# Attention of a streaming encoder on one core: all prompt heads first, then all sample batches

## The chip, the cores and the metric

The kernel runs on one core of one Trainium2 chip. The metric is device time in microseconds, lower is better. A core has TensorE (PE; its weight loads are listed as PEld), VectorE (DVE), ScalarE (ACT), GpSimd (POOL) and SyncE (SP), which issues all DMAs here. Each engine runs its own program in order; they meet at semaphores. SBUF is the on-chip memory of 128 partitions, PSUM the banks that matmuls write.

## The reference, cut to what matters

One step of a two-layer encoder, for a prompt of 512 frames (4 tiles of 128) and for 8 sample streams of 16 frames each (together a fifth tile). Layer one is gated linear attention. Layer two is multi-head latent attention with 8 heads; its keys and values come from a latent row c_kv of 256 and a rotary key of 64 per frame:

```
k_nope = ckv @ w_uk            # 8 heads of 128
k = concat([k_nope, krope])    # 192 per head
v = ckv @ w_uv                 # 8 heads of 128
s = einsum('bqhd,bshd->bhqs', q, k) * 192 ** -0.5
s = where(k_chunk <= q_chunk, s, -inf)      # chunks of 64
p = softmax(s)
o = einsum('bhqs,bshd->bqhd', p, v) * silu(gate)
x = x + rmsnorm(o @ w_out)
```

The prompt attends to its own 512 frames. Each sample stream attends to a cache of 512 latent rows (cache_ckv, cache_krope) and to its own 16 frames. Everything is fp32.

## The kernel before

**Numbers as pairs.** Matmul operands are held as pairs of fp32r tiles, hi and lo, and each product is three matmuls (`mm3`). A hi tile is a copy on ScalarE (`copy`), a lo tile the difference on VectorE (`low`), so nearly every result of TensorE passes ScalarE and then VectorE.

**One order for all.** `steps()` writes out one list of steps. `PARTS` says which engines have a part in each. Each engine walks the list and does its parts in that order, after a wait for the engine ahead in `PARTS`; a step without TensorE begins with its first engine. Steps of TensorE use four PSUM banks in turn, and a step waits until the bank's user four steps back has been read (`before_bank`).

**Weights.** A piece of weights is loaded to one of four staging buffers, scaled by a gain on GpSimd where there is one, then copied to a slab in two halves (hi by ScalarE, lo by VectorE). The load of piece n + 4 is issued when VectorE is through with piece n. There are two slabs, a slab is taken again once its last user on TensorE is done.

**Layer two, in order.** gb(s, j): gate columns. cT, qT: latents turned. qr, qrT: rotary queries. For the samples the up-projection is absorbed in the query: qns(p) projects the queries of two heads, wt(p) turns their w_uk by transposes on TensorE, qabs(p) multiplies both. Then the loop of 8 passes, in which pass h does prompt head h and sample batch h:

- qn(h), kh(h): queries and keys of a prompt head; vh: values of two heads.
- S(h, u): scores in two units, VectorE takes maxima, ScalarE exponentials. N(h, u): VectorE scales them by 1/sum. T(h, u): turned on TensorE. O(h), Oh(h): times values, gate, pair.
- ldc(b): SP loads cache_ckv (craw, 512 KB) and cache_krope of a batch, two buffers, freed when cs(b - 2) and cr(b - 2) are done. ct(b), cr(b): both turned by 12 transposes, then pairs. cs(b): GpSimd makes the pair of cn, the cache as values.
- ss(b): scores of a batch; st(b): turned; sv(b): times cn; cx(b): turned into qab, which so uses.

After the loop y("B", s) and ys("B", s) are the four column parts of the output projection for prompt and samples, so and soh the samples' values, yt the last part by tile, oy the store. The same functions with "A" are those of layer one; oT(t) turns its tile t, wo are the weights.

A pass of the loop reads:

```
out += [("S", h, 0), ("S", h, 1), ("N", h, 0), ("N", h, 1)]
out += [("ss", h), ("cs", h)]
out += [("cx", h - 1)]
out += [("qn", h + 1), ("kh", h + 1)]
out += [("T", h, 0), ("T", h, 1), ("st", h)]
load(("hd", h + 2))
out += [("ct", h + 1), ("cr", h + 1)]
out += [("ldc", h + 2)]
out += [("O", h), ("Oh", h)]
out += [("sv", h)]
```

Of the kernel before, what the change touches and what calls it, by code (L numbers as in the profile page):

```python
# [6 lines left out]
P = 128  # L7
# [37 lines left out]
def slabs():  # L45
# [7 lines left out]

    out = {"glr": [[("a_w_in", 0, KD, 2 * HA * DK + 2 * HA * DV, RANK, "a_norm_pre")]]}
# [50 lines left out]
def steps():  # L105
# [18 lines left out]
    for h in range(HA):  # L124
# [40 lines left out]
def project_out(out, load, ph):  # L165
# [5 lines left out]
    else:  # L171

        out += [("y", ph, 0), ("so",), ("soh",)]
# [22 lines left out]
def latent_layer(out, load):  # L196
# [6 lines left out]
    out += [("gb", 3, 0), ("cT", 0), ("cT", 1), ("gb", 3, 1), ("cT", 2), ("cT", 3), ("cT", 4)]  # L203
# [3 lines left out]
    out += [("qr", 0), ("qr", 1), ("gb", 1, 0), ("qrT", 0), ("qr", 2), ("qrT", 1), ("qr", 3), ("qrT", 2), ("qr", 4)]  # L207
    load(("pre", 0))
    out += [("gb", 1, 1)]
    out += [("qrT", 3), ("qns", 0), ("wt", 0)]  # L210
    load(("pre", 1))
    load(("gb", 0))
    out += [("qrT", 4), ("qabs", 0), ("qns", 1), ("wt", 1)]
    load(("pre", 2))
    out += [("gb", 0, 0), ("qabs", 1), ("qns", 2), ("wt", 2), ("ldc", 0), ("ldc", 1), ("gb", 0, 1)]
    load(("pre", 3))
# [5 lines left out]
    for h in range(HB):  # L222
        more = h + 1 < HB
        out += [("S", h, 0), ("S", h, 1), ("N", h, 0), ("N", h, 1)]
        if not more:
            out += [("sv", h - 1)]
        out += [("ss", h), ("cs", h)]
        if h:
            out += [("cx", h - 1)]
        else:  # L230
            out += [("vh", 0)]
        if more:
            out += [("qn", h + 1), ("kh", h + 1)]
        out += [("T", h, 0), ("T", h, 1), ("st", h)]
        if h + 2 < HB:
            load(("hd", h + 2))
        if more:
            out += [("ct", h + 1), ("cr", h + 1)]
            if h + 2 < HB:
                out += [("ldc", h + 2)]  # L240
        else:
            load(("wo", "B", 0))
        out += [("O", h), ("Oh", h)]
        if not more:
            out += [("sv", h)]
        if h + 2 < HB:
            if h % 2:
                out += [("vh", h // 2 + 1)]
        if h + 2 < HB:
            out += [("sv", h)]  # L250
    load("uv")
    out += [("cx", SB - 1), ("ldk",)]
    load(("wo", "B", 1))
# [5 lines left out]
    "och": ("sp",), "ldc": ("sp",), "oy": ("sp",), "keep": ("sp",), "ldk": ("sp",), "yt": ("pe", "act"), "qns": ("pe", "act", "dve"), "xn": ("act", "pool", "dve"), "xT": ("pe", "act", "dve"), "glr": ("pe", "act"),  # L259
# [10 lines left out]
    "wt": ("pe", "act"), "N": ("dve",), "Oh": ("act", "dve"), "cx": ("pe", "act", "dve"), "soh": ("act", "dve"), "kh": ("pe", "act", "dve"), "vh": ("pe", "act", "dve"), "qabs": ("pe", "act", "dve"),  # L270
# [70 lines left out]
def program(nc, dram, outs):  # L341
# [7 lines left out]
    for n in ("a_w_in", "a_w_out", "b_w_in", "b_w_uq", "b_w_out"):  # L349
        w_dram[n] = dram[n][0].rearrange("(k p) n -> p k n", p=P)  # L350
    uq_rope = w_dram["b_w_uq"].rearrange("p k (h n) -> p k h n", n=NOPE + ROPE)

    ctx = ExitStack()
    with ctx:
# [36 lines left out]
        post = sb("post", [P, D])  # L391
        lat_gain = sb("lat_gain", [P, KL])
# [45 lines left out]
        cT = pair("cT", [P, KC, TOK])  # L438
# [8 lines left out]
        wT = pair("wT", [P, 2 * KL])  # L447
        qN_s = pair("qN_s", [P, 2 * P])
# [1161 lines left out]
```

## Time and profile before

| | us |
|---|---|
| median of 3 runs | 748.53 |
| lowest, highest | 747.96, 754.56 |
| profiled execution | 748.36 |
| its span, first to last instruction | 746.6 |
| mean granted TensorE clock | 0.952 of full |

The rows further down come from that one profiled execution. Times in them count from the start of its span. A granted clock of 1.00 is 2.4 GHz, 0.50 is 1.2 GHz; a mean between them is a mixture. Matmuls overlap, so the time that a step takes on TensorE is read from the start of its first instruction to the start of the next step's, and not from the durations. The letter L with a number is the line in the kernel; L1265 to L1267 are the three matmuls of `mm3`, L767 is `copy`, L979 is `low`. The sign <- after an idle time names what ended it.

### The profile page before, as it was taken

What the parts mean: (1) busy time and instruction counts of PE and PEld (TensorE: products, weight loads), DVE (VectorE), ACT (ScalarE), POOL (GpSimd) and SP (SyncE); (2) the same over time, 40 slices, a digit from 0 to 9 for tenths busy, and PEclk for the clock granted to TensorE, in tenths of its full rate; (3) what the DMA queues carried; (4) which work ended last, traced back from release to release, by engine and by line L of the source; (5) the groups of instructions that cost most, each with busy time, mean ns of one, the idle gap of its engine ahead of it and who ended that gap; (6) DMA issues with size and microseconds to landing.
All of it is one profiled execution on the core that took longest, in us unless ns stands there. A gap on an engine that the chain in (4) does not pass through costs nothing.

```text
span 746.6 us, 12627 instructions
## 1 busy us (share of the span) xinstructions
PE 668.5 (90%) x4954; PEld 632.7 (85%) x4954; DVE 444.0 (59%) x651; ACT 294.9 (39%) x564; POOL 178.8 (24%) x179
## 2 busy tenths in 40 slices
PE   2796897999999977998899999989989999978995
PEld 1666896999999967997899989988878787878995
DVE  4416328467558566226765767536778878785324
ACT  5264423233234133235422422644465565544221
POOL 4500104306117034116342410320202122110004
PEclk9788998999999989999899999898999999999999
DMA  9302303613425254213123410433221111207103
GB/s 305 91 0 58 101 13 104 185 56 112 125 64 169 57 176 142 57 58 137 68 79 88 134 36 6 138 105 100 61 60 60 45 31 58 64 2 278 34 1 141
DMA packets 73261, 67.19 MB, mean 90 GB/s; under 512 B 13154, under 2 KB 69730, under 8 KB 73075
## 3 DMA queue, kind: packets, MB, share of 16 engines
q1 hardware_dynamic: 73202, 66.39, 28.8%
q8 instruction: 40, 0.66, 0.4%
q14 instruction: 19, 0.15, 0.1%
HBM read 55.60 MB, written 10.78 MB: 89 GB/s over the span
## 4 chain that ended last, share of the span: by engine, by line
PE 61%; DVE 22%; ACT 8%; issue 5%; POOL 2%; DMA 0%; SPq 0%; DVEq 0%; ACTq 0%; POOLq 0%
PE bank L1265 19%; PE bank L1266 19%; PE bank L1267 19%; DVE slab_lo L979 4%; DVE pT_lo L979 2%; ACT prob L937 1%; DVE oT_lo L979 1%; DVE hat_lo L979 1%; PE bank L1305 1%; DVE sT_lo L979 1%; ACT slab_hi L767 1%; DVE stat L1241 1%; DVE kN_lo L979 1%; DVE stat L1215 1%; PE bank L1457 1%
## 5 line engine op out<-in xcount | busy, mean ns | idle before, releaser
L1265 PE MATMUL bank<-slab_hi,hat_hi 128*128 128x256 f32 (+1 forms) x600 | 173.4, 289 | 15.1 <-DVE hat_lo L979 10.0
L1266 PE MATMUL bank<-slab_lo,hat_hi 128*128 128x256 f32 (+1 forms) x600 | 171.5, 286 | 0.0
L1267 PE MATMUL bank<-slab_hi,hat_lo 128*128 128x256 f32 (+1 forms) x600 | 171.2, 285 | 0.0
L1265 PEld LDWEIGHTS bank<-slab_hi,hat_hi 128*128 128x128 f32 x600 | 118.3, 197 | 17.6 <-DVE hat_lo L979 10.6
L1266 PEld LDWEIGHTS bank<-slab_lo,hat_hi 128*128 128x128 f32 x600 | 118.6, 198 | 0.0
L1267 PEld LDWEIGHTS bank<-slab_hi,hat_lo 128*128 128x128 f32 x600 | 118.4, 197 | 0.0
L979 DVE TENSOR_TENSOR slab_lo<-stage,slab_hi 128x1024 fp32r<-128x1024 f32 (+4 forms) x75 | 91.0, 1213 | 18.5 <-ACT slab_hi L767 16.1
L1265 PE MATMUL bank<-hat_hi,slab_hi 128*128 128x320 f32 (+1 forms) x272 | 86.0, 316 | 1.3 <-DVE slab_lo L979 0.9
L767 ACT ACTIVATE slab_hi<-stage 128x1024 fp32r<-128x1024 f32 (+4 forms) x75 | 74.5, 994 | 28.6 <-issue 14.5
L1266 PE MATMUL bank<-hat_lo,slab_hi 128*128 128x320 f32 (+1 forms) x272 | 85.0, 313 | 0.0
L1267 PE MATMUL bank<-hat_hi,slab_lo 128*128 128x320 f32 (+1 forms) x272 | 84.8, 312 | 0.0
L721 POOL TENSOR_TENSOR stage<-stage,gain_a_norm_pre 128x1024 f32<-128x1024 f32 (+1 forms) x25 | 46.9, 1876 | 39.8 <-DMA stage<-in_a_w_in_dram 38.1
L1265 PEld LDWEIGHTS bank<-hat_hi,slab_hi 128*128 128x128 f32 (+1 forms) x272 | 50.8, 187 | 2.9 <-ACT slab_hi L767 0.7
L1266 PEld LDWEIGHTS bank<-hat_lo,slab_hi 128*128 128x128 f32 (+1 forms) x272 | 50.8, 187 | 0.8
L1267 PEld LDWEIGHTS bank<-hat_hi,slab_lo 128*128 128x128 f32 (+1 forms) x272 | 50.7, 186 | 0.8
L1267 PE MATMUL bank<-slab_hi,oT_lo 128*128 128x256 f32 x160 | 44.6, 279 | 0.0
L747 POOL CAST cn_hi<-craw 128x1024 fp32r<-128x1024 f32 x8 | 8.3, 1039 | 134.9 <-PE bank L1267 134.9
L731 POOL TENSOR_SCALAR stat<-stat 128x1 f32<-128x1 f32 (+1 forms) x8 | 2.4, 306 | 145.1 <-ACT junk L873 128.8
L1265 PE MATMUL bank<-slab_hi,qS 128*128 128x256 f32 x128 | 35.9, 280 | 0.0
L877 ACT ACTIVATE junk<-bank 128x256 bf16<-128x256 f32 x30 | 11.2, 384 | 62.3 <-PE bank L1267 62.3
L1266 PE MATMUL bank<-slab_lo,qS 128*128 128x256 f32 x128 | 35.7, 279 | 0.0
L1305 PE MATMUL bank<-const,rows 128*128 128x128 f32 x120 | 18.1, 308 | 18.1 <-DVE rows L1016 14.8
(320 smaller groups left out, 1598.1 us busy)
## 6 DMA issues: line engine op xcount, KB each, us to landing
stage<-in_a_w_in_dram SPq DMA_DIRECT2D x24, 512.0 KB, 4.7
stage<-in_b_w_in_dram SPq DMA_DIRECT2D x10, 512.0 KB, 4.2
st_s<-in_state_gla_dram SPq DMA_DIRECT2D x4, 1024.0 KB, 6.5
out_dram<-st_s SPq DMA_DIRECT2D x4, 1024.0 KB, 5.2
stage<-in_a_w_out_dram SPq DMA_DIRECT2D x8, 512.0 KB, 4.6
craw<-in_cache_ckv_dram SPq DMA_DIRECT2D x8, 512.0 KB, 4.6
stage<-in_b_w_out_dram SPq DMA_DIRECT2D x8, 512.0 KB, 4.5
stage<-in_b_w_uq_dram SPq DMA_DIRECT2D x16, 192.0 KB, 2.7
```

The source lines that it names most:

```text
L721: last = pool.tensor_tensor(spot(n, i), spot(n, i), over(gain[g][:, k0:k1], cols), MUL)
L747: link(pool.tensor_copy(cn[0][:, :, :], craw[b % 2][:, :, :]))
L767: return act.activation(out, in_, ACT.Copy)
L877: last = act.activation(junk[:, i * 256:(i + 1) * 256], row[:, i * 256:(i + 1) * 256], ACT.Square, accum_out=S1(("y", ph, t), t=s))
L937: last = act.activation(prob[u][:, c0:c0 + i + 1, :], bank[:, j, 0:(i + 1) * P].rearrange("p (s n) -> p s n", n=P), ACT.Exp, scale=SCALE, ...
L979: return dve.tensor_tensor(lo, full, raw(hi), SUB)
L1215: ins = dve.reduce_max(S1(("S", h, u), t=j), bank[:, j, 0:(i + 1) * P], AX.X)
L1241: link(dve.reduce_max(S1(("ss", b)), row[:, 0:TOK], AX.X))
L1265: pe.matmul(out, a[0], b[0], start=first, stop=False)
L1266: pe.matmul(out, a[0], b[1], start=False, stop=False)
L1267: return pe.matmul(out, a[1], b[0], start=False, stop=last)
L1305: last = pe.transpose(row[:, k * P:(k + 1) * P], rows[:, t, k * P:(k + 1) * P], ident)
```

## The change

The sample batches leave the loop of the prompt heads. Heads are done first, with a head's T, S of the next and qn, kh, qabs of the next but one in one pass; batches 0 and 1 are begun in the last two passes; then `samples` does all batches. In detail:

- qn(h) covers prompt and samples (two halves of 320 columns), qns is gone. w_uk comes turned from HBM (an input w_ukT prepared on the host), wt is gone; qabs is per head.
- vh(g, t) sets the values of four heads for a tile, all eight steps ahead of the heads; vN holds all heads.
- The cache is also given turned (ckvT, kropeT, prepared on the host). ldT loads sT_raw, ldR loads sk_raw (both halves of the partitions), ldN loads craw. ct(b) and cr(b) are then only pairs: ct on ScalarE and VectorE, cr on ScalarE and GpSimd, cs on ScalarE and GpSimd. sT_raw lies in the place of sT_lo, sk_raw in that of skL, craw in that of cn_lo, with two of each.
- N(h, u): VectorE takes 1/sum, ScalarE scales.
- y("B", 0) becomes y0(t), tile by tile, between batches; oT of layer one comes ahead of a weight load.

```diff
@@ in steps()
             for t in range(EARLY_GATE, NT):
                 out += [("gl", t), ("oT", t - EARLY_GATE)]
+            out += [("oT", t) for t in range(NT - EARLY_GATE, NT)]
             load(("wo", "A", 1))
-            out += [("oT", t) for t in range(NT - EARLY_GATE, NT)]
@@ in project_out()
-        out += [("y", ph, 0), ("so",), ("soh",)]
+        out += [("so",), ("soh",)]
@@ in latent_layer()
+    load(("uvn", 0))
+    load(("uvn", 1))
+    out += [("gb", 0, 0), ("qrT", 4), ("gb", 0, 1)]
     load(("hd", 0))
-    out += [("qabs", 2), ("ct", 0), ("cr", 0), ("qns", 3), ("wt", 3)]
     load(("hd", 1))
-    out += [("qn", 0), ("kh", 0), ("qabs", 3)]
...
+    out += [("vh", 0, t) for t in range(NP)] + [("vh", 1, 0), ("vh", 1, 1)]
+    load(("hd", 2))
+    out += [("qn", 0), ("kh", 0), ("vh", 1, 2), ("vh", 1, 3), ("qabs", 0)]
+    load(("hd", 3))
+    prompt_heads(out, load)
+    samples(out, load)
+
+
+def prompt_heads(out, load):
+
+    for h in range(-1, HB):
+        if h >= 0:
+            out += [("T", h, 0), ("T", h, 1)]
+        if h + 1 < HB:
+            out += [("S", h + 1, 0), ("S", h + 1, 1), ("N", h + 1, 0), ("N", h + 1, 1)]
         if h + 2 < HB:
+            out += [("qn", h + 2), ("kh", h + 2)]
+        if h >= 0 and h + 4 < HB:
+            load(("hd", h + 4))
+        if h == 4:
             load(("wo", "B", 0))
+        if h == HB - 2:
+            out += [("ct", 0), ("cr", 0), ("ldR", 1), ("ldN", 1)]
+            load("uv")
+        if h == HB - 1:
+            out += [("ct", 1), ("cr", 1), ("ss", 1), ("ldT", 3), ("ldR", 3)]
+        if h >= 0:
+            out += [("O", h), ("Oh", h)]
         if h + 2 < HB:
+            out += [("qabs", h + 2)]
+        if h == 4:
+            out += [("ldT", 0), ("ldR", 0), ("ldN", 0)]
+        if h == HB - 3:
+            out += [("ldT", 1)]
+        if h == HB - 2:
+            out += [("ss", 0), ("ldT", 2), ("ldR", 2), ("cs", 0)]
+
+
+def samples(out, load):
+
+    out += [("cs", 1)]
+    for b in range(SB):
+        out += [("st", b)]
+        if b + 2 < SB:
+            out += [("ct", b + 2), ("cr", b + 2), ("ss", b + 2)]
+            if b + 4 < SB:
+                out += [("ldT", b + 4), ("ldR", b + 4)]
+        if b in (1, 3):
+            out += [("y0", b // 2)]
+        if b:
+            out += [("cx", b - 1)]
+        if b == SB - 1:
+            load(("wo", "B", 1))
+            out += [("y0", 2)]
+        out += [("sv", b)]
+        if b + 2 < SB:
+            out += [("ldN", b + 2), ("cs", b + 2)]
+    out += [("ldk",), ("y0", 3), ("cx", SB - 1)]
@@ in PARTS
+    "N": ("dve", "act"), "ct": ("act", "dve"), "cr": ("act", "pool"), "cs": ("act", "pool"),
...
@@ SyncE
+                elif kind == "ldT":
                     b = step[1]
+                    after(sp, "pe", *(("ss", b - 2) if b > 1 else ("O", (4, 5)[b])))
+                    sp.dma_start(sT_raw[b % 2][:, :, :], dram["ckvT"][b]).then_inc(turned_in[b % 2], 16)
+                elif kind == "ldN":
+                    b = step[1]
+                    after(sp, "pe", *(("sv", b - 2) if b > 1 else ("S", HB - 1, 1) if b else ("O", 4)))
                     sp.dma_start(craw[b % 2][:, :, :], dram["cache_ckv"][b].rearrange("(s p) n -> p s n", p=P)).then_inc(cache_in[b % 2], 16)
@@ GpSimd
+                    last = pool.tensor_tensor(cn_lo[b % 2][:, :, :], craw[b % 2][:, :, :], raw(cn_hi[b % 2][:, :, :]), SUB)
+                elif kind == "cr":
+                    after(pool, "act", *step)
+                    b = step[1]
+                    last = pool.tensor_tensor(skL[b % 2][:, :], sk_raw[b % 2][:, :], raw(skS[b % 2][:, :]), SUB)
@@ ScalarE
+                elif kind == "ct":
+                    b = step[1]
+                    act.wait_ge(turned_in[b % 2], 16 * (b // 2 + 1))
+                    last = copy(sT_hi[b % 2][:, :, :], sT_raw[b % 2][:, :, :])
+                elif kind == "cr":
+                    b = step[1]
+                    act.wait_ge(rotary_in[b % 2], 32 * (b // 2 + 1))
+                    last = copy(skS[b % 2][:, :], sk_raw[b % 2][:, :])
+                elif kind == "cs":
+                    b = step[1]
+                    act.wait_ge(cache_in[b % 2], 16 * (b // 2 + 1))
+                    last = copy(cn_hi[b % 2][:, :, :], craw[b % 2][:, :, :])
@@ VectorE
+                elif kind == "ct":
+                    b = step[1]
+                    last = low(sT_lo[b % 2][:, :, :], sT_raw[b % 2][:, :, :], sT_hi[b % 2][:, :, :])
@@ TensorE, step ss
+                    after(pe, "dve", "ct", b)
+                    after(pe, "pool", "cr", b)
+                    after(pe, "dve", "qabs", HB - 1)
```

## Rows read from the trace of the kernel before

**Rows 1.** The page: busy us (share of span) and instructions of each engine.

```profile
PE 668.5 (90%) x4954; PEld 632.7 (85%) x4954; DVE 444.0 (59%) x651; ACT 294.9 (39%) x564; POOL 178.8 (24%) x179
```

**Rows 2.** By stretch: length, busy us per engine, granted clock, DMA share, GB/s.

```profile
516.00:677.00 161.00, 148.05 (x963) 130.97 (x962) 127.24 (x224) 86.94 (x169) 29.10 (x19) 0.99 0.16 49
```

**Rows 3.** Timeline of TensorE: start us, us, what [idle before <-releaser].

```profile
292.87 0.36 PE L1265 MATMUL bank<-slab_hi,hat_hi 128*128 128x256 f32 x1 [4.58 <-DVE hat_lo L979]
...
443.37 0.39 PE L1265 MATMUL bank<-hat_hi,slab_hi 128*128 128x320 f32 x1 [0.37 <-DVE slab_lo L979]
...
450.48 0.49 PE L1438 MATMUL bank<-const,qrn 128*64 128x128 f32 x3
...
504.23 0.30 PE L1265 MATMUL bank<-qlT_hi,slab_hi 128*128 128x128 f32 x1 [2.72 <-DVE slab_lo L979]
...
515.74 0.47 PE L1265 MATMUL bank<-kN_hi,qN_hi 128*128 128x512 f32 x1 [0.46 <-DVE kN_lo L979]
...
665.90 0.45 PE L1547 MATMUL bank<-const,ctxn 128*128 128x128 f32 x1 [3.12 <-DVE ctxn L1250]
```

**Rows 4.** Timeline of TensorE: first instruction of each step, one loop pass.

```profile
598.56 0.40 PE L1265 MATMUL bank<-kN_hi,qN_hi 128*128 128x512 f32 x1
...
602.13 0.44 PE L1265 MATMUL bank<-sT_hi,qab_hi 128*128 128x512 f32 x1
...
604.99 0.41 PE L1547 MATMUL bank<-const,ctxn 128*128 128x128 f32 x2
...
605.16 0.48 PE L1265 MATMUL bank<-qlT_hi,slab_hi 128*128 128x512 f32 x1
...
607.32 0.39 PE L1265 MATMUL bank<-cT_hi,slab_hi 128*128 128x512 f32 x1
...
608.69 1.25 PE L1499 MATMUL bank<-const,prob 128*128 128x128 f32 x10
...
610.54 1.09 PE L1512 MATMUL bank<-const,craw 128*128 128x128 f32 x8
...
612.30 0.47 PE L1265 MATMUL bank<-pT_hi,vN_hi 128*128 128x512 f32 x1 [0.23 <-DVE pT_lo L979]
...
614.28 0.28 PE L1265 MATMUL bank<-cn_hi,spT_hi 128*128 128x256 f32 x1
...
616.06 0.40 PE L1265 MATMUL bank<-kN_hi,qN_hi 128*128 128x512 f32 x1
```

**Rows 5.** By stretch, columns as in rows 2.

```profile
292.90:300.20 7.30, 7.30 (x50) 7.30 (x51) 1.08 (x1) 0.00 (x0) 3.79 (x2) 0.77 0.30 84
...
666.00:669.00 3.00, 3.00 (x16) 3.00 (x17) 1.19 (x3) 2.01 (x5) 0.00 (x0) 0.53 0.00 0
```

**Rows 6.** Timelines of VectorE and ScalarE, step S of that pass.

```profile
601.07 0.89 DVE L1215 TENSOR_REDUCE stat<-bank 128x1 f32<-128x512 f32 x2
603.37 0.17 DVE L1217 TENSOR_SCALAR stat<-stat 128x2 f32<-128x2 f32 x1
603.67 0.58 ACT L937 ACTIVATE prob<-bank,stat 128x384 f32<-128x384 f32 x1
```

**Rows 7.** Groups by shape: xcount | busy us, mean ns | idle before.

```profile
L767 ACT ACTIVATE slab_hi<-stage 128x1024 fp32r<-128x1024 f32 x16 | 17.0, 1060 | 4.9 <-POOL stage L721 4.5
L979 DVE TENSOR_TENSOR pT_lo<-bank,pT_hi 128x640 fp32r<-128x640 f32 x16 | 13.2, 824 | 0.8 <-ACT pT_hi L767 0.3
```

**Rows 8.** DMA issues: xcount, KB each, median us to landing.

```profile
craw<-in_cache_ckv_dram SPq DMA_DIRECT2D x8, 512.0 KB, 4.6
```

**Rows 9.** Timelines of GpSimd and VectorE.

```profile
617.51 2.39 POOL L748 TENSOR_TENSOR cn_lo<-craw,cn_hi 128x1024 fp32r<-128x1024 f32 x1
...
618.41 2.04 DVE L979 TENSOR_TENSOR oT_lo<-rows,qS 128x512 fp32r<-128x512 f32 x1 [0.83 <-ACT qS L767]
...
657.41 0.69 DVE L979 TENSOR_TENSOR oT_lo<-rows,qS 128x512 fp32r<-128x512 f32 x1 [0.83 <-ACT qS L767]
```

**Rows 10.** Timeline of TensorE: first matmul of step so.

```profile
688.77 0.23 PE L1265 MATMUL bank<-qab_hi,slab_hi 128*128 128x128 f32 x1
```

More of the change, by code:

```diff
@@ L206, in latent_layer @@
     load(("gb", 1))
[L207 to L211, printed above, removed]
+    out += [("qr", 0), ("qr", 1), ("qr", 2), ("qrT", 0), ("gb", 1, 0), ("qrT", 1), ("qr", 3), ("qrT", 2), ("qr", 4)]
     load(("gb", 0))
-    out += [("qrT", 4), ("qabs", 0), ("qns", 1), ("wt", 1)]
-    load(("pre", 2))
-    out += [("gb", 0, 0), ("qabs", 1), ("qns", 2), ("wt", 2), ("ldc", 0), ("ldc", 1), ("gb", 0, 1)]
@@ L216, in latent_layer @@
-    load(("pre", 3))
+    out += [("gb", 1, 1), ("qrT", 3)]
+    load(("uvn", 0))
+    load(("uvn", 1))
+    out += [("gb", 0, 0), ("qrT", 4), ("gb", 0, 1)]
     load(("hd", 0))
-    out += [("qabs", 2), ("ct", 0), ("cr", 0), ("qns", 3), ("wt", 3)]
     load(("hd", 1))
-    out += [("qn", 0), ("kh", 0), ("qabs", 3)]
[L222 to L234, printed above, removed]
-        if h + 2 < HB:
[L236 to L241, printed above, removed]
-            load(("wo", "B", 0))
-        out += [("O", h), ("Oh", h)]
-        if not more:
-            out += [("sv", h)]
-        if h + 2 < HB:
[L247 to L250, printed above, removed]
@@ new lines, in program @@
+        sT_lo = [put(block_at[(4, 1)[i]], f"sT_lo{i}", [P, KC, PAST], fp32r) for i in range(2)]
+        sT_raw = [put(block_at[(4, 1)[i]], f"sT_raw{i}", [P, KC, PAST]) for i in range(2)]
+        cn_hi = [put(block_at[(7, 3)[i]], f"cn_hi{i}", [P, PAST // P, KL], fp32r) for i in range(2)]
+        cn_lo = [put((block_at[6], kN_at)[i], f"cn_lo{i}", [P, PAST // P, KL], fp32r) for i in range(2)]
+        craw = [put((block_at[6], kN_at)[i], f"craw{i}", [P, PAST // P, KL]) for i in range(2)]
+        place[0] = lat_gain_at
@@ L1124, in _ @@
                                 else dve.tensor_scalar(v, o, S1(("o", h), stat2, t), None, MUL))
+                elif kind == "y0":
+                    t = step[1]
+                    dve.wait_ge(post_in, 48)
+                    last = tt(y_rows[:, t, 0:256], bank[:, 0, 0:256], post[:, 0:256], MUL)
                 elif kind in ("y", "ys"):
@@ L1200, in _ @@
                 elif kind == "qn":
-                    last = low(qN[1][:, :], bank[:, 0, :], qN[0][:, :])
-                elif kind == "qns":
-                    last = low(qN_s[1][:, :], bank[:, 0, 0:2 * P], qN_s[0][:, :])
+                    hi, lo = (x[:, :].rearrange("p (a n) -> p a n", a=2) for x in qN)
+                    last = low(lo, bank[:, :, 0:HALF], hi)
                 elif kind == "kh":
@@ L1391, in _ @@
                     ready(("wo", ph, s))
-                    after(pe, "dve", *(("oT", NP - 1 if kind == "y" else NP) if ph == "A" else ("Oh", HB - 2)))
                     last = natural(row, ("wo", ph, s), range(NP) if kind == "y" else [NP], 256, KD, hat if ph == "A" else None)
+                elif kind == "y0":
+                    t = step[1]
+                    ready(("wo", "B", 0))
+                    after(pe, "dve", "Oh", HB - 1)
+                    last = natural(row, ("wo", "B", 0), [t], 256, KD, None)
                 elif kind == "yt":
@@ L1542, in _ @@
                     for s in range(NT):
-                        last = mm3(bank[:, 0, 0:KL], cut(spT, A_, slice(s * P, (s + 1) * P)), cut(cn, A_, s) if s < NT - 1 else cut(cn_s, A_, A_), s == 0, s == NT - 1)
+                        last = mm3(bank[:, 0, 0:KL], cut(spT, A_, slice(s * P, (s + 1) * P)), cut((cn_hi[b % 2], cn_lo[b % 2]), A_, s) if s < NT - 1 else cut(cn_s, A_, A_), s == 0, s == NT - 1)
                 elif kind == "cx":
```

270 lines of the change are left out of this document (134 added, 136 removed), and 2 rows, old and new, of the table PARTS.

## The prediction, on record before the result

> **What bounds the kernel now.** I read the page first: TensorE is busy 668.5 of 746.6 us, 90%, and no other engine is above 59% [rows 1]. So time is won where TensorE's work is removed or its waits are closed, and lost where it has to wait. The stretch 516 to 677 us is the attention loop, in which a prompt head and a sample batch alternate: TensorE 148.1 of 161 us at a mean granted clock of 0.99, VectorE 127.2, ScalarE 86.9 [rows 2]. That loop is TensorE-bound because a head and a batch fill each other's waits. The timeline of TensorE then gives the few places where it really waits [rows 3] and the length of each step, as the distance from its first start to the next step's [rows 4]: S 3.57 us, ss 2.86, cx 0.17, qn 2.16, kh 1.37, T and st (together 15 transposes) 1.85, ct and cr with the wait behind them 1.76, O 1.98, sv 1.78.
>
> The profiled execution took 748.36 us with a span of 746.6; the 1.8 us outside are kept. The median of the runs shown is 748.53, so sums made on this trace stand for it.
>
> **Part 1, the weights of wo A 1 behind the last oT.** Today TensorE waits 4.58 us at 292.87, with two weight pieces between the turned tiles on ScalarE and VectorE [rows 3], and the 7.3 us after it have a mean granted clock of 0.77 [rows 5]; at full clock they would be 7.3 x 0.77 = 5.6. Behind the change y("A", 0) waits tile by tile for hat, which is there. 4.6 + 1.7 = 6.3 us gone. The pieces then run under y("A", 0), 96 matmuls of 256 columns, 11.4 us. That cover is ample.
>
> **Part 2, the sample queries with the prompt's, and all values at once.** From gb(1, 0) to the first S is 515.74 - 443.37 = 72.4 us [rows 3]. Afterwards this stretch holds 4 gb of 7.1 (48 matmuls of 320 columns, 0.148 each [rows 3]) = 28.4; 3 qr of 18 matmuls of 256 columns at sv's 0.119 = 6.4; 5 qrT, 40 transposes at 0.11 = 4.4; 8 vh of 6 matmuls of 512 columns, each as long as a kh, 1.37 = 11.0; qn of two halves of 320 columns, 18 x 0.148 = 2.65, kh 1.37, qabs 6 x 0.11 = 0.65. Sum 54.9. Gone are qns and wt, the cache's first turning, and waits such as the 2.72 us at 504.23 [rows 3], since eight weight pieces fewer pass the engines. With 1 us for new small waits the first S starts at 443.4 - 6.3 + 55.9 = 493, 22.7 us earlier than now. GpSimd, too, scales less.
>
> **Part 3, the prompt heads alone.** On TensorE a head is T 1.2, S 3.57, qn 2.65, kh 1.37, O 1.98, qabs 0.65: 11.4 us. But every step ping-pongs between TensorE, ScalarE and VectorE in one fixed order, and the batch that used to fill it is gone. I added up, from S's first reduction to the next one's, the steps that wait for each other: reductions 2 x 1.25 on VectorE and the second unit's exponentials on ScalarE, 0.58 for the first of two and by width 0.5 for the other, 1.1 [rows 6]; N, now on ScalarE, 1280 columns at its SBUF rate (1060 ns for 1024 [rows 7]) with four starts, 1.9; the copies of qn 0.74, kh 0.63 and the weight piece 0.98 on ScalarE; the piece's low half 1.1 and O 0.7 on VectorE; ScalarE's Oh 0.66; then VectorE's Oh 0.9, qabs 0.45 and T 2 x 0.85 (824 ns for 640 [rows 7]); handovers 0.25. That is 13.6 us, above TensorE's 11.4, and banks do not relieve it: S waits for the bank of O and of qabs, four steps back. Bounds for a head are 11.4 (TensorE alone) and 14.5 (plus what a dip of the clock adds); I take 13.6, the sum of rows. The first head comes 11.5 after 493, six more periods less 2 for the head without a piece: S(7) starts at 493 + 11.5 + 79.6 = 584.
>
> Heads 6 and 7 carry ss(0) and ss(1) in a place where only O is left to hide anything. Before ss(0) ScalarE has exp, N, ct and cr in a row and then GpSimd skL, so TensorE waits from 584 + 6 to 584 + 12.9; before ss(1) come T's copies, ct, cr and GpSimd again. Following both, O(7) ends 33 us after S(7) starts, at 617, of which 15.3 are matmuls. Batch 0 then needs cs(1), st(0), ct(2), cr(2) and GpSimd's two halves before ss(2) can start; sv(0) ends at 631.7.
>
> **Part 4, the sample batches, the largest term.** The load ldN(b+2) waits for sv(b), since craw now lies in the place of cn_lo. ScalarE's cs(b+2), which waits for that load, comes next in its order, and behind it are queued st(b+1), ct(b+3) and cr(b+3). TensorE does st(b+1), then ss(b+3) needs ct(b+3) and cr(b+3). So from the end of sv(b): SP 0.1, landing 4.6 [rows 8], ScalarE's cs 1.1, GpSimd's cn_lo 2.4 [rows 9] (under it ScalarE does st, ct, cr), VectorE's sT_lo 1.25, GpSimd's skL of half the columns 1.2, handovers 0.35: 11.0 us in which TensorE has 0.6 of work. That sT_lo and skL follow cn_lo one after the other, and not beside it, I take from oT_lo: 0.69 us alone, 2.04 while cn_lo runs, ending 0.55 after it [rows 9]. Today sT_lo reads PSUM and escapes; turned on load it has two SBUF operands. Bound below: beside each other, 1.2 less per cycle.
>
> The Trainium skill, GPSIMD Engine Reference, section 1 (Specifications), says that GpSimd shares its SBUF interface with VectorE where VectorE has two SBUF inputs; without that rule the five cycles would be 6 us shorter, with it the sum above stands, and the trace agrees by the 2.04 beside 0.69.
>
> Then TensorE: ss 2.86, cx 0.17, sv 1.78 = 4.9 at full clock. After 3.12 us of waiting at 662.8 to 665.9 the work that followed had a granted clock of 0.53 [rows 3, 5], so after 10 us of it each burst starts at 1.2 GHz. Bounds: 0 to 4.9 more; I take 3.0, part of the burst. A cycle is 11.0 + 4.9 + 3.0 = 18.9 us, and 21.7 with a y0 (24 matmuls, 2.85). sv(0) to sv(5): 3 x 18.9 + 2 x 21.7 = 100.1, to 731.8. sv(6) still waits for its load, cs, st: 7.5 + 3.0 = 10.5; sv(7) 6.5 with y0(2) in it; y0(3) 2.85: 751.6.
>
> The Trainium skill, TensorE: Matmul & The Clock Gate, section "HAM oscillation — how this bites in real kernels", describes bursts that each start cold because a load is waited for in between; were the whole burst cold, the five cycles would take 9.5 us more. The same skill, DMA: Bandwidth & Descriptors, "Rules for kernel authors", wants a DMA issued early and waited for late; this order does the reverse, and the row of the landing is what it costs.
>
> **Part 5, the tail.** From so to the end is 746.6 - 688.77 = 57.8 us [rows 10]; y0's work, 11.4 us there before, has moved and not gone. With 1.2 for cx(7): 810.6, and with 1.8 outside the span 812.4.
>
> TensorE's saved work is real: qns about 8, wt 3.5, the turnings ct and cr 11, less 8 x 0.5 for wider qn. It is about 19 us, and the waits of part 4 are 6 x 10.
>
> **Rivals.** (a) All stays fed, the side on which it is faster: if the loads of a batch land before ScalarE asks, and heads and batches go at TensorE's rate, then from 493: prompt 8.3 + 6 x 11.4 + 15.6 = 92.3, batches 49.5, tail 57.8 gives 692.6 and 694 us. It turns on ldN landing within the 5 us of TensorE work of a batch while ScalarE has nothing queued behind it. Against it stands the wait for sv(b) itself: no landing of 4.6 us fits into zero. (b) The load's wait is hidden in some way, but ct and cr still stand between st and ss: cycles of 11.5 and 14.5, b = 6 without its wait: 812 - 37 - 6, 769 us. For it: ScalarE is only 54% busy in the loop [rows 2]. (c) As forecast, but the prompt goes at 11.4 a head: 812 - 13 = 799. For it: six fixed steps that I chained may overlap better; against it, VectorE's own sum is near 10 of 13.6.
>
> **How the numbers follow.** Forecast 0.74, (c) 0.12, (b) 0.08, (a) 0.06. Bounds around 812: clock -15 to +9.5, GpSimd and VectorE -6, landings 4.0 to 4.9 and the loads of the turned cache ahead of ldN -3 to +7, heads -13 to +5. Not all low ends come together, so 780; the upper ends give 834. (b) and (a) are left out, with some of the tails. Within 1%, about what can be told from no change here, lies no case but a mixture, 0.01; faster is (a), 0.05 to 0.06; slower 0.93.
>
> **What would show it.** In the changed kernel: no wait of 4 us before y("A", 0); first S near 493; about 13.6 us from one head's S to the next with TensorE near 0.85 busy; from 617 on TensorE below half busy, with a granted clock near 0.7 or less; cn_hi on ScalarE started by the DMA of in_cache_ckv in six batches, and ss waiting for skL of GpSimd or sT_lo of VectorE. I am wrong if cn_hi waits for no DMA, or if a batch takes less than 12 us.

## The result and the profile after

The changed kernel takes 825.1 us (median of 4 runs, 818.14 to 828.27) against 748.82 for the kernel before beside it: ratio 1.0988, interval 1.0896 to 1.108, slower by a tenth. The forecast was 812 with a range of 780 to 834. The profiled execution took 823.4 us, its span is 821.3, its mean granted clock 0.901. In one experiment below two of the four runs are more than 1.5% above its fastest, at a lower granted clock, and are left out of its median and ratio.

The page's busy times answer to [rows 1]:

```profile
PE 670.9 (82%) x4778; PEld 633.8 (77%) x4778; DVE 415.4 (51%) x616; ACT 308.0 (38%) x582; POOL 179.2 (22%) x171
```

TensorE has 176 instructions less and is busy 2.4 us more. The matmuls saved are real, but part of the rest ran at half clock, and the share fell from 90% to 82%: 74.7 us of span were added, all of them idle time or slow matmuls. By stretch, answering to [rows 2] (columns as there), the first line being prompt heads and the second sample batches:

```profile
518.00:598.00 80.00, 70.49 (x440) 64.22 (x439) 50.73 (x104) 52.28 (x111) 0.00 (x0) 0.98 0.18 57
640.00:747.00 107.00, 53.49 (x282) 47.41 (x282) 25.12 (x41) 25.71 (x42) 22.80 (x11) 0.71 0.19 59
```

With heads alone TensorE is busy 88%; with batches alone 50%, at a granted clock of 0.71. No other engine is busy for a quarter of that stretch. No engine is at its limit there; each waits for another, or for a load.

The timeline of TensorE gives the milestones that the prediction named ([rows 3, 4, 10] are those of before):

```profile
290.96 0.37 PE L1346 MATMUL bank<-slab_hi,hat_hi 128*128 128x256 f32 x1
...
415.88 0.69 PE L1493 MATMUL bank<-const,ckvn 128*128 128x128 f32 x2 [5.71 <-DVE rows L1269]
...
544.15 0.50 PE L1346 MATMUL bank<-kN_hi,qN_hi 128*128 128x512 f32 x1 [0.54 <-DVE rows L1057]
...
555.21 0.30 PE L1346 MATMUL bank<-qN_hi,slab_hi 128*128 128x128 f32 x1 [1.18 <-DVE qN_lo L1061]
...
557.72 0.50 PE L1346 MATMUL bank<-kN_hi,qN_hi 128*128 128x512 f32 x1 [0.54 <-DVE rows L1057]
...
599.85 0.48 PE L1346 MATMUL bank<-kN_hi,qN_hi 128*128 128x512 f32 x1
...
612.51 0.77 PE L1346 MATMUL bank<-sT_hi,qab_hi 128*128 128x512 f32 x1 [6.86 <-POOL skL L823]
...
647.36 0.38 PE L1601 MATMUL bank<-const,sprob 128*128 128x128 f32 x2
...
742.65 0.38 PE L1601 MATMUL bank<-const,sprob 128*128 128x128 f32 x2
...
763.46 0.30 PE L1346 MATMUL bank<-qab_hi,slab_hi 128*128 128x128 f32 x1 [1.47 <-DVE qab_lo L1061]
```

In order: y("A", 0) without its long wait; cT(3), which now waits 5.71 us; two heads' S 13.57 us apart, with a wait of qabs for qN_lo and one of S for the O product; S(7); ss(0); the transposes of st that stand right behind sv(0) and behind sv(5), 95.3 us apart; so. Against before, the first qr is 5.8 us later (444.42; 438.58), the way from it to the first S 17.3 shorter (59.9; 77.2), the way from there to so 86.1 longer (259.1; 173.0), and the tail from so the same (57.84 and 57.8). 5.8 - 17.3 + 86.1 = 74.7, the difference of the spans.

One batch cycle, from the end of sv(2) at 688.08, in the timelines of SP's queue, ScalarE, GpSimd, VectorE and TensorE:

```profile
688.28 0.39 SPq L752 DMA_DIRECT2D craw<-in_cache_ckv_dram  x1
...
692.95 1.06 ACT L842 ACTIVATE cn_hi<-craw 128x1024 fp32r<-128x1024 f32 x1 [4.23 <-DMA craw<-in_cache_ckv_dram]
694.04 0.70 ACT L842 ACTIVATE spT_hi<-bank 128x640 fp32r<-128x640 f32 x1
694.77 1.06 ACT L842 ACTIVATE sT_hi<-sT_raw 128x1024 fp32r<-128x1024 f32 x1
695.86 0.63 ACT L842 ACTIVATE skS<-sk_raw 128x512 fp32r<-128x512 f32 x1
...
694.15 2.36 POOL L819 TENSOR_TENSOR cn_lo<-craw,cn_hi 128x1024 fp32r<-128x1024 f32 x1 [13.25 <-ACT cn_hi L842]
696.63 2.07 POOL L823 TENSOR_TENSOR skL<-sk_raw,skS 128x512 fp32r<-128x512 f32 x1
...
695.93 1.65 DVE L1061 TENSOR_TENSOR sT_lo<-sT_raw,sT_hi 128x1024 fp32r<-128x1024 f32 x1 [0.27 <-ACT sT_hi L842]
...
698.96 0.77 PE L1346 MATMUL bank<-sT_hi,qab_hi 128*128 128x512 f32 x1 [10.17 <-POOL skL L823]
```

Read it as a chain: the load is issued 0.2 us behind sv(2), ScalarE stands 4.23 us with everything queued behind cn_hi, and then a copy and a subtraction follow one another until TensorE starts ss 10.88 us after sv. The last row names skL as the releaser, but skL is only the last link: the chain begins with the wait for the load. The page adds up the waits ahead of all eight ss, each with two such first matmuls (columns as in [rows 7]):

```profile
L1346 PE MATMUL bank<-sT_hi,qab_hi 128*128 128x512 f32 x16 | 11.1, 697 | 70.6 <-POOL skL L823 70.6
```

### The profile page after: what moved, and what is told of

Its sections match the earlier page's. It is cut to its first block, busy times and chain, and to the rows that moved or that the text cites. A ratio compares the mean times of both kernels' runs of the same rounds, so it can differ in the third digit from the quotient of the medians.

```text
span 821.3 us, 12267 instructions
## 1 busy us (share of the span) xinstructions
PE 670.9 (82%) x4778; PEld 633.8 (77%) x4778; DVE 415.4 (51%) x616; ACT 308.0 (38%) x582; POOL 179.2 (22%) x171
## 4 chain that ended last, share of the span: by engine, by line
PE 64%; DVE 14%; ACT 9%; POOL 5%; issue 4%; DMA 4%; SPq 0%; DVEq 0%; ACTq 0%; POOLq 0%
PE bank L1346 20%; PE bank L1347 19%; PE bank L1348 19%; DMA craw<-in_cache_ckv_dram 3%; DVE slab_lo L1061 3%; POOL skL L823 2%; POOL cn_lo L819 2%; ACT prob L1001 2%; ACT prob L1007 1%; ACT cn_hi L842 1%; DVE pT_lo L1061 1%; PE bank L1388 1%; PE bank L1400 1%; DVE stat L1303 1%; ACT slab_hi L842 1%
## 5 line engine op out<-in xcount | busy, mean ns | idle before, releaser
L1061 DVE TENSOR_TENSOR slab_lo<-stage,slab_hi 128x1024 fp32r<-128x1024 f32 (+3 forms) x69 | 86.0, 1246 | 12.5 <-ACT slab_hi L842 10.3
L842 ACT ACTIVATE slab_hi<-stage 128x1024 fp32r<-128x1024 f32 (+3 forms) x69 | 70.7, 1025 | 28.6 <-issue 14.5
L1346 PE MATMUL bank<-sT_hi,qab_hi 128*128 128x512 f32 x16 | 11.1, 697 | 70.6 <-POOL skL L823 70.6
L1346 PEld LDWEIGHTS bank<-sT_hi,qab_hi 128*128 128x128 f32 x16 | 4.9, 309 | 73.0 <-issue 72.2
L819 POOL TENSOR_TENSOR cn_lo<-craw,cn_hi 128x1024 fp32r<-128x1024 f32 x8 | 18.8, 2356 | 103.4 <-ACT cn_hi L842 103.4
L823 POOL TENSOR_TENSOR skL<-sk_raw,skS 128x512 fp32r<-128x512 f32 x8 | 15.7, 1965 | 100.3 <-ACT skS L842 99.6
```

The lines of the kernel that those rows point to most:

```text
L819: last = pool.tensor_tensor(cn_lo[b % 2][:, :, :], craw[b % 2][:, :, :], raw(cn_hi[b % 2][:, :, :]), SUB)
L823: last = pool.tensor_tensor(skL[b % 2][:, :], sk_raw[b % 2][:, :], raw(skS[b % 2][:, :]), SUB)
L842: return act.activation(out, in_, ACT.Copy)
L1061: return dve.tensor_tensor(lo, full, raw(hi), SUB)
L1346: pe.matmul(out, a[0], b[0], start=first, stop=False)
```

## The experiments

Each edit below is to the changed kernel, except where another is named; three dots stand for lines left out. Gains are given against 825.1 us. What lies ahead of an edit scatters from trace to trace: six of the kernels have the same code up to the transposes of the latent, and the first of these starts at 405.56 to 411.49 us in their traces.

**The load's wait, taken out of ScalarE's queue.** The copy of batch b+1's natural cache, and GpSimd's subtraction with it, moves from right behind its load to one batch later:

```diff
-    out += [("cs", 1)]
     for b in range(SB):
         out += [("st", b)]
...
+        if b + 1 < SB:
+            out += [("cs", b + 1)]
...
-            out += [("ldN", b + 2), ("cs", b + 2)]
+            out += [("ldN", b + 2)]
```

> The changed kernel with one step moved: cs(b+1), the values of the next batch, comes behind ss(b+2) in the order of ScalarE and GpSimd, and no longer directly behind the issue of its load. All loads and waits stay. If the load's wait at the head of ScalarE's queue is what stretches the batches (the forecast's part 4), the batch period falls from 17.1 us (20 to 24 with a y0) to about 11, since cs and the landing (4 to 5 us, 1.0 on ScalarE, part of 2.4 on GpSimd) leave the way to ss: sv(0) to sv(5) takes 60 to 65 us in place of 95, and the kernel 785 to 795 us. If instead the pair of the turned cache (ct, cr and GpSimd's skL) sets the period, the load's wait being only in its shadow, the period falls by less than 2 us and the kernel stays above 810.

Measured: 792.39 us, ratio to before 1.0589 (1.0527 to 1.065), 33 us less. The transposes behind sv(0) and sv(5):

```profile
647.43 0.27 PE L1602 MATMUL bank<-const,sprob 128*128 128x128 f32 x1
...
716.54 0.27 PE L1602 MATMUL bank<-const,sprob 128*128 128x128 f32 x1
```

The heads are where they were (647.43 for 647.36), and the five cycles take 69.1 us for 95.3, a little over the 60 to 65 expected; the total lies where it was expected. ss still waits 4.6 to 5.8 us in each batch. So the load at the head of ScalarE's queue is confirmed as the largest cost, but not as all of it. What the wait alone costs is not separated from the 1.06 us copy and the 2.36 us subtraction, which left the way to ss with it.

**The turned cache's copies a batch earlier as well.** On top of the last edit, ct and cr of batch b+3 stand behind ss(b+2), no longer ahead of their own ss, and those of batch 2 behind the last head's O:

```diff
+        if h == HB - 1:
+            out += [("ct", 2), ("cr", 2)]
...
-            out += [("ct", b + 2), ("cr", b + 2), ("ss", b + 2)]
+            out += [("ss", b + 2)]
+            if b + 3 < SB:
+                out += [("ct", b + 3), ("cr", b + 3)]
```

> As late_cs, and ct and cr of batch b+3 are also put one batch ahead, behind ss(b+2) instead of ahead of ss(b+3), so that ss finds them done. Both loads stay where they are issued. The forecast's theory: with neither the load nor the preparation of the cache between st and ss, TensorE is fed; a batch costs its matmuls (5.4 us, 8.3 with a y0) or the work of ScalarE (about 5.4) with handovers, 7 to 9 us; the granted clock in the batches goes back above 0.95; the kernel takes 760 to 770 us. The rival, contention of GpSimd and VectorE for SBUF (cn_lo and skL against sT_lo), would hold the period near 11 us, the work of these three being 7 us and more: 785 us.

Measured: 772.12 us over the two runs that count (766.63 and 777.61), ratio 1.03 (1.0218 to 1.0383), 53 us less than the changed kernel; the other two took 782.16 and 783.28, and the median of all four is 779.88, 45 less. sv(0) to sv(5) is 48.2 us (640.84 to 689.08), 9.6 a batch, between the 7 to 9 of the forecast's theory and the rival's 11. The granted clock there is 0.85, not above 0.95. Both halves of what the prediction chained are real: the load ahead of the copies, and the copies ahead of ss. Two cycles still had ss waiting 3.3 us for qab_lo, whose first half had queued behind the copies on ScalarE.

**The order of the latent's transposes.** One half of the gate block goes back between them:

```diff
-    out += [("gb", 3, 0)] + [("cT", t) for t in range(NT)] + [("gb", 3, 1)]
+    out += [("gb", 3, 0), ("cT", 0), ("cT", 1), ("gb", 3, 1), ("cT", 2), ("cT", 3), ("cT", 4)]
```

> The changed kernel with the turned latents in the old order: cT(0), cT(1), gb(3,1), cT(2) to cT(4), in place of all five ahead of gb(3,1). The trace of the changed kernel shows a wait of 5.7 us of TensorE at cT(3) for the bank of gb(3,0), and half clock behind it, together 8 us that the forecast did not have. If the order is the cause, the kernel becomes 7 to 8.5 us faster (about 816); if the wait comes from the work of VectorE ahead of it in any case, it only moves to the next step and under 2 us are won.

Measured: 814.46 us (812.77 to 817.38), ratio 1.0867 (1.0812 to 1.0921), 10.6 less. From the first transpose to the first qr it is 27.04 us (412.20 to 439.24), to the hundredth what it is before the change, for 35.39 in the changed kernel (409.03 to 444.42), and the waits left around the transposes are 0.25 and 0.33 us. In the changed kernel the 5.71 us of waiting is followed by a stretch at a granted clock of 0.79:

```profile
415.80:432.30 16.50, 16.32 (x90) 15.42 (x91) 7.26 (x19) 4.01 (x9) 3.79 (x2) 0.79 0.23 67
```

A wait of 5.7 us cost 8.35 in this trace, and 7.0 to 8.3 in the five others that have the same order.

**Part 1 alone, on the kernel before.** The weights of wo A 1 are loaded behind the last oT, and y("A", 0) waits tile by tile:

```diff
-            load(("wo", "A", 1))
             out += [("oT", t) for t in range(NT - EARLY_GATE, NT)]
+            load(("wo", "A", 1))
...
+                    if name[0] == "wo" and name[1] == "A":
+                        after(pe, "dve", "oT", t)
...
-                    after(pe, "dve", *(("oT", NP - 1 if kind == "y" else NP) if ph == "A" else ("Oh", HB - 2)))
+                    if ph == "B":
+                        after(pe, "dve", "Oh", HB - 2)
```

> The kernel before with part 1 of the change alone: the last two oT of layer one ahead of the weights of wo A 1, and y of layer one waiting tile by tile. The forecast gave 6.3 us for it; the trace of the changed kernel shows y starting 1.9 us sooner and 2.5 us won by the first gate column. Forecast: 742.5 us; by the trace of the changed kernel: 746. A rival is that the clock's dip only moves, and then it gives 1 to 2 us.

Measured: 746.54 us, ratio 0.9951 (0.9927 to 0.9976), so 1.8 to 5.5 us less than before. From the start of the last 24 transposes to y("A", 0) it is 2.58 us (289.31 to 291.89) for 7.41 before (285.46 to 292.87), and the 7.3 us behind y("A", 0)'s start are at full clock:

```profile
291.90:299.20 7.30, 7.30 (x65) 7.30 (x63) 5.80 (x5) 3.78 (x4) 0.00 (x0) 1.00 0.19 58
```

In its place the edit gives the 4.8 + 1.7 = 6.5 us of the forecast. The whole kernel keeps 2.2 of them by the medians, some 3.7 by the ratio. In all eleven profiled kernels that have this edit the last head's samples begin later than in the kernel before, ahead of anything that the edit touches (261.88 to 264.32 us; 261.50), and in nine of them the 24 matmuls between the transposes take 4.4 us for 2.8, with a granted clock of 0.82 for 0.88 around them. Whether that is the clock's scatter against one lucky profile, or something that follows from the order of loads, was not tried; the scatter of the start of the latent's transposes, 6 us, is large enough to cover it.

**What holds the prompt heads.** In the changed kernel, ScalarE between the exponentials and qN_hi, and VectorE's qN_lo:

```profile
537.76 2.07 ACT L1007 ACTIVATE prob<-prob,stat 128x512 f32<-128x512 f32 x4
539.86 0.70 ACT L842 ACTIVATE qN_hi<-bank 128x640 fp32r<-128x640 f32 x1
...
540.67 0.82 DVE L1061 TENSOR_TENSOR qN_lo<-bank,qN_hi 128x640 fp32r<-128x640 f32 x1 [2.47 <-ACT qN_hi L842]
```

The scalings N, which the change moved from VectorE to ScalarE, hold qN_hi for 2.1 us although qn has ended. Put back:

```diff
-    "N": ("dve", "act"),
+    "N": ("dve",),
...
-                    last = dve.tensor_scalar(r, r, 0.5, None, MUL)
+                    for j, (i, c0) in enumerate(zip(UNITS[u], (0, UNITS[u][0] + 1))):
+                        v = prob[u][:, c0:c0 + i + 1, :]
+                        last = dve.tensor_scalar(v, v, r[:, j:j + 1], 0.5, MUL, MUL)
...
-                    after(pe, "act", "N", h, 1)
+                    after(pe, "dve", "N", h, 1)
```

> The changed kernel, but with the scaling of each head's probabilities (N) back on VectorE, as it was before the change; nothing else moved. In the changed kernel's trace ScalarE runs the four scalings of a head in 2.10 us (537.76 to 539.86) ahead of qN_hi, though the matmuls of qn ended at 537.0; qN_lo then ends at 541.49 and TensorE's qabs waits 1.19 us for it, and the following S waits 0.54 us for the O product, which VectorE reaches late. Theory A (the prompt heads are held by this chain, which the move of N to ScalarE made): qN_hi starts about 2.1 us earlier, VectorE takes about 1.4 us for the scalings (rows of the kernel before), both waits go, a head takes about 12.0 us instead of 13.57, and the kernel takes 10 to 12 us less (about 814). Theory B (the heads are bound by TensorE's own work and by the sum of the copies, whichever engine takes them): VectorE gets 1.4 us more a head, a wait for VectorE takes the place of the one for ScalarE, and the kernel stays within 3 us of 825.

Measured: 802.87 us (799.83 to 806.27), ratio 1.0687 (1.0615 to 1.0758), 22 less. ScalarE and VectorE in the same place, and TensorE's qabs without a wait:

```profile
540.88 0.71 ACT L842 ACTIVATE qN_hi<-bank 128x640 fp32r<-128x640 f32 x1
...
541.15 0.69 DVE L1315 TENSOR_SCALAR prob<-prob,stat 128x384 f32<-128x384 f32 x2
541.87 0.82 DVE L1061 TENSOR_TENSOR qN_lo<-bank,qN_hi 128x640 fp32r<-128x640 f32 x1
...
543.41 0.22 PE L1348 MATMUL bank<-qN_hi,slab_hi 128*128 128x128 f32 x1
...
545.33 0.50 PE L1348 MATMUL bank<-kN_hi,qN_hi 128*128 128x512 f32 x1
```

The head goes from 13.57 to 11.62 us (the next S starts at 556.95), which is TensorE's own work (S 3.72, qn 2.70, kh 1.38, O 1.90, qabs 0.62, T 1.30). The mechanism is theory A's, but its price of 10 to 12 us was too small. I had looked for the two waits, 1.73 us a head, and got 1.95. The seven head periods make 13.7 us (95.5; 81.8 from the first S to S(7)), and from S(7) to the end of O(7) it is 1.7 less. The other 7 us of the medians' distance have no place that the edit touches: between the two profiles 4.7 us lie ahead of the first qr, and 3.5 in the first batch cycle, which took 23.7 us in the changed kernel's profile and 20.3 here, and also 20.3 in the runs with only cT's order or only skL altered. In that one cycle ss took 5.36 us for 4.52 and y0 4.71 for 2.81, at half clock. So they look like scatter from one profile to the next; no run shows what they are in the medians.

**The place of O instead.** For heads 0 to 5 O(h) and Oh(h) stand ahead of qn(h+2):

```diff
+        if 0 <= h < HB - 2:
+            out += [("O", h), ("Oh", h)]
         if h + 2 < HB:
             out += [("qn", h + 2), ("kh", h + 2)]
...
-        if h >= 0:
+        if h >= HB - 2:
             out += [("O", h), ("Oh", h)]
```

> The changed kernel with only the order of one pass altered for heads 0 to 5: O(h) and its copy Oh(h) stand ahead of qn(h+2) and kh(h+2), so that the O product is early. By the trace, the wait of S for the O product (0.54 us a head) goes, but qn ends 1.9 us later on TensorE, and Oh (0.67 us) stands on ScalarE between the scalings and qN_hi, so the wait of qabs for qN_lo grows from 1.19 to about 1.7 us. Theory A (the chain through ScalarE's N and qN_hi sets the head): nothing gained, within 2 us of 825. Theory B (the order on TensorE sets it, the place of O being the fault): the head goes to about 12 us and the kernel to about 814.

Measured: 815.88 us (812.05 to 819.32), ratio 1.0848 (1.0764 to 1.0933), 9 less: within 2 us of theory B's 814 and not theory A's number, but a head does not go to 12. S no longer waits, and qabs waits 1.00 us, not the 1.7 that I had worked out, since TensorE's steps stood later too; a head takes 12.55. The wait of S for the O product thus was the order's fault, and the one of qabs ScalarE's. Both go with N on VectorE.

**GpSimd's subtraction.** skL on VectorE, behind sT_lo:

```diff
-    "cr": ("act", "pool"), ...
+    "cr": ("act", "dve"), ...
```

> The changed kernel with one part altered: the low half of the rotary keys (skL) is formed on VectorE behind sT_lo, instead of on GpSimd behind cn_lo. In the changed kernel's trace one batch has skL on GpSimd from 696.63 for 2.07 us, and ss starts at 698.96; VectorE's sT_lo starts at 695.93 and takes 1.65 us, and a subtraction of 128x512 takes VectorE 0.69 us when alone. Theory A (GpSimd's subtraction is the last link of a chain that otherwise stands): ss's wait ends at 698.0 to 698.4, so 0.5 to 0.9 us less in each of 6 cycles, 3 to 6 us less in all. Theory B (the link before it, ScalarE's three copies behind the load's wait, is what counts, and VectorE queues): under 2 us. Neither expects the 4.2 us of waiting for the load to change.

Measured: 823.68 us (818.78 to 828.38), ratio 1.0962 (1.0876 to 1.1048), not told apart from the changed kernel. The subtraction falls from 2.07 us to 0.69:

```profile
694.75 1.65 DVE L1061 TENSOR_TENSOR sT_lo<-sT_raw,sT_hi 128x1024 fp32r<-128x1024 f32 x1 [0.26 <-ACT sT_hi L842]
696.44 0.69 DVE L1061 TENSOR_TENSOR skL<-sk_raw,skS 128x512 fp32r<-128x512 f32 x1
```

ss's wait is shorter by 0.4 us in the batch cycles that end last (8.96 and 9.07 for 9.34 and 9.46), not 0.5 to 0.9, and ss itself, begun earlier in the slow stretch, takes 5.36 and 5.33 us for 5.03 and 4.94. From sv to sv it is 17.1 us in both kernels. What the link gave is the difference of 1.12 and 0.73 us behind sT_lo's end, since skL's 2.07 us were half a wait for VectorE, and the rest of theory A's sum was not there.

**All four together, and beyond.** First late cs, early ct, the order of cT and N on VectorE in one kernel; second, the first two batches' turned copies a head earlier besides, and cx ahead of the copies:

> The changed kernel with the four single edits measured so far together: the transposes of the latent (cT) split around the gate block as before the change; N back on VectorE; the natural cache's copies (cs) one batch later; the turned cache's copies (ct, cr) one batch earlier. Theory A (the excess of the changed kernel is made of separate stalls, each where it was found): the medians add up, 825.1 less 10.6, less 22.2, less 45.2, that is 747, within 5 us, so level with the kernel before. Theory B (they share one resource, so that what one gives another takes back, for instance loads that arrive no earlier while the heads end sooner, or a clock that falls where the waits went): at least 10 us above the sum, 757 or more.

> The edits of the run beside it, and two more: the first two batches' turned copies (ct, cr of 0 and 1) are issued one head earlier, so that ss(0) and ss(1) don't wait 6.9 and 7.4 us for them; and in each batch the copy of cx stands ahead of the cache's copies on ScalarE, since cx's bank waited there for 3.3 us in two batches. Theory A (what is left in the sample batches is the order on ScalarE): 10 to 14 us of the first two waits and some 5 of the others go, and the kernel takes 730 to 738, faster than the kernel before. Theory B (what is left is the loads' own time, landed 4 to 5 us after issue, and each batch's slot comes free no sooner): the waits come back at a later batch, and it takes within 5 us of the run beside it.

Measured: 754.21 us, ratio 1.0037 (0.9999 to 1.0076), and 754.92 us, ratio 1.005 (1.0012 to 1.0089). The first kernel lies 7 us above the expected sum of 747, between the two theories' bounds. But that sum takes 45.2 us for the two cache edits; with 53.0, from the runs that count, it is 739, and 15 above it is theory B's side. Together the edits give 71 us of the 78 or 86 that they give singly: most of the excess was separate stalls, and how much is shared stays open. The second kernel went as its theory B had it in size, not in cause. ss(0) no longer waits, but ss(1) waits 9.12 us and others 2.2 to 6.0. Its trace shows what stood ahead of them on ScalarE: the two slab pieces for so, and the copies sT_hi and skS ahead of pT_hi and spT_hi. None of these waits begins with a load; only cn_hi of the last batch waits for one, 1.11 us. So the order was written anew from that trace (the edit is to this second kernel):

```diff
         if h == HB - 2:
             out += [("ldR", 1), ("ldN", 1)]
-            load("uv")
         if h == HB - 1:
-            out += [("ss", 1), ("ldT", 3), ("ldR", 3), ("cs", 0)]
+            out += [("cs", 0), ("ss", 1), ("ldT", 3), ("ldR", 3)]
...
         if h == HB - 2:
-            out += [("ss", 0), ("ct", 1), ("cr", 1), ("ldT", 2), ("ldR", 2)]
+            out += [("ct", 1), ("ss", 0), ("cr", 1), ("ldT", 2), ("ldR", 2)]
...
         out += [("st", b)]
+        if b + 3 < SB:
+            out += [("ct", b + 3), ("cr", b + 3)]
         if b + 2 < SB:
             out += [("ss", b + 2)]
...
-        if b + 3 < SB:
-            out += [("ct", b + 3), ("cr", b + 3)]
...
+        if b == 5:
+            load("uv")
```

> The kernel of the last run (the four edits, and the first two batches' turned copies a head earlier) with its order altered by what its trace shows: in every batch the turned cache's copies (ct, cr of batch b+3) stand between st(b) and ss(b+2), so that ScalarE and VectorE make them while TensorE runs ss, and ss's exponential and the next spT copy have no copy ahead of them; ct(1) ahead of ss(0) and cs(0) ahead of ss(1); the two pieces of the slab for so are converted in batch 5 instead of head 6, where they held the O product and the maximum of ss(0) for 3.6 us. Theory A (the waits that came back, 9.1 us at ss(1) and 2.2 to 6.0 us at six later places, are ScalarE's order, not the loads): a plain batch takes 7 to 8 us from sv to sv, one with y0 10 to 11, sv(7) ends some 10 to 14 us sooner, and the kernel takes 740 to 746, faster than the kernel before. Theory B (each load comes too late: its slot is freed by ss and the data lands 4 us later): the waits stay, with the load as what ends them, and it takes 750 to 756.

Measured: 736.9 us (732.95 to 740.58), ratio 0.9832 (0.9793 to 0.9871): 1.7% faster than the kernel before and 88 us faster than the changed one, and below theory A's 740 to 746. The windows of sv(0) to sv(5), the changed kernel first, this one second:

```profile
647.40:742.60 95.20, 45.93 (x245) 41.04 (x243) 23.07 (x36) 24.24 (x39) 22.13 (x10) 0.70 0.19 60
```

```profile
619.58:654.87 35.29, 33.71 (x244) 31.15 (x244) 21.01 (x36) 22.40 (x38) 19.50 (x9) 0.99 0.47 147
```

The same matmuls take 35.3 us for 95.2: TensorE busy 96% for 48%, at 0.99 for 0.70. Of ss's waits three are left:

```profile
L1354 PE MATMUL bank<-sT_hi,qab_hi 128*128 128x512 f32 x16 | 8.0, 499 | 11.7 <-DVE pT_lo L1067 6.6 <-POOL skL L829 4.8 <-ACT sprob L1036 0.3
```

One load is still waited for in this trace: cn_hi of the last batch waits 4.85 us for it, and sv(7) then 1.75 us for GpSimd. Loads, engines and places in memory are the changed kernel's. Only the order, that of the loads included, and the engine of N differ.

## Why the prediction was right, and where its terms were off

**Direction and mechanism.** Both stood: the wait for sv, the load behind it, and ScalarE's in-order queue made a cycle that TensorE's saved work could not pay for. The first experiment, which moved the copy that waits for the load, gave back 33 us, the second 20 more (12 by the median of all its runs).

**Part 1** was right in its place (6.5 us on the kernel before for 6.3), but the changed kernel arrived there 2.8 us late (the last head's samples start at 264.32; 261.50), and gb(3, 0) starts 2.5 us earlier than before, not 6.3.

**Part 2**: from the first qr to the first S it is 59.9 us; the forecast's 493 is 60.7 behind the qr of before moved up by part 1 (438.6 - 6.3). But the first S came at 504.32. The step that failed is one that the prediction does not hold: the change also puts all five transposes of the latent ahead of gb(3, 1), a line that the diff of the change above leaves out. That was taken as free and cost 8.35 us, 5.71 of it a wait for the gate block's product on VectorE. The other 3.8 is what part 1 lacked, less the 0.8 of the stretch behind the qr.

**Part 3** held, with 13.57 us for a head against 13.6; but the first head took 13.3 and not 11.5, the one with the wo slab's two pieces 15.1, and the last, without a piece, no 2 us less, so S(7) came 95.5 us behind the first S for 91.1. From S(7) to the end of O(7) it took 33.35 for 33, and from there to the end of sv(0) 14.2 for 14.7. The chain of the sum is in the trace. Behind N, which ends at 553.4, ScalarE and VectorE go on without a gap to the O product, whose end at 557.67 frees the bank for S at 557.72:

```profile
554.16 0.60 ACT L842 ACTIVATE kN_hi<-bank 128x512 fp32r<-128x512 f32 x1
554.79 0.95 ACT L842 ACTIVATE slab_hi<-stage 128x896 fp32r<-128x896 f32 x1
...
555.85 1.09 DVE L1061 TENSOR_TENSOR slab_lo<-stage,slab_hi 128x896 fp32r<-128x896 f32 x1
556.98 0.69 DVE L1057 TENSOR_TENSOR rows<-bank,rows 128x512 f32<-128x512 f32 x1
```

Its rival (c), 11.4 a head, is where the head stands once N is back on VectorE (11.62). My chain had the scalings at 1.9 us on ScalarE, and without them it is 11.7, about as long as TensorE's own work: I passed over that it is this move which makes the chain bind.

**Part 4**: in the cycle shown it is 10.88 us from sv to the start of ss for 11.0, and the terms are the forecast's too. cn_hi starts 4.87 us behind sv for 4.7 (load issued 688.28, cn_hi at 692.95); in four of the six such cycles it is 4.0 to 4.2, which is most of what those are shorter. The chain behind cn_lo was as forecast: cn_lo ends at 696.51, sT_lo 1.07 us later at 697.58, and skL 1.12 later at 698.70, one after the other for 1.25 and 1.2. Their own rows say 1.65 and 2.07 because each began while the other engine was still at work, and stood. This is what the prediction took from [rows 9] and the Trainium skill's GPSIMD Engine Reference, section 1 (Specifications), and the trace agrees. The half clock cost ss some 2 us a cycle (4.5 to 5.4 us for 2.86), not 3.0, and the 4.9 of TensorE's work is 4.81 by its own terms. A cycle so took 17.0 to 17.15 for 18.9, with y0 20.3 for 21.7, though the first, with y0, took 23.7 in this profile; the five 95.3 for 100.1. Rival (b), with the load hidden and ct and cr still ahead of ss, is what the first experiment built: its cycles took 11.5 to 13.2 us, and 16.1 and 16.6 with a y0, for 11.5 and 14.5.

**Part 5** was right to 0.1 us (57.84).

So 823.4 against 812.4 for the profiled execution is 11.0 us: +11.3 up to the first S (8.35 from cT), +4.4 from the heads, -4.8 from the five cycles, -1.0 from S(7) to sv(0), sv(6) and sv(7) together, +0.5 from there to so (4.6; 2.85 and 1.2 were counted), and 0.6 in roundings and in the time outside the span (2.1 for 1.8). Of these cT alone is a step that was missing; the others are sizes. That the heads' and the cycles' errors have opposite signs and nearly cancel is luck. Rival (a), that all stays fed, did not happen; its 694 us was not reached by the best order tried either, 736.9, where 11.7 us of waits for ss and a mean granted clock of 0.942 stay.

## What to carry to other kernels

In a fixed order on each engine, an instruction that waits for a load makes everything behind it wait for it, so a copy belongs one period behind its load and one period ahead of its use. Ask of a trace which link of a chain began it; the one named last may be worth next to nothing when made short, as skL was. And an operation moved to the less busy engine (ScalarE 44.2 of 80 us, VectorE 62.7, before) can still lengthen the chain: what counts is who queues behind it there.

## What the runs showed of the hardware that was not expected

- Subtractions with both operands in SBUF excluded each other on GpSimd and VectorE as if they held one lock: whichever began second ended about one full time of its own after the first. sT_lo (128x1024) on VectorE took 1.23 us when it began first, and 1.65 to 2.17 when GpSimd was at work, ending 1.07 to 1.09 us after GpSimd's end each time but one (1.14, its own time 1.22). skL (128x512) on GpSimd took 1.27 us at the least, and 2.07 in the cycle shown, ending 1.12 us after sT_lo. So the duration in a row of these operations is partly a wait that no row names; the ends are to be compared.
- After waits of 5.7 and 10.2 us TensorE's granted clock was 0.79 over the next 16 us and 0.70 over the batches: idle time of TensorE was paid a second time in slow matmuls. What a wait shorter by 0.4 us in front of such a burst (skL) had won was given back in the burst, in three cycles of one run.
